# Last projection of the second block in split fp32r halves, with the halves made by ScalarE and VectorE

**Profiler page.** How to read it: one execution, slowest core, us unless ns; L and a number is a source line. 1 busy time by engine, 2 the same in 40 slices (tenths; PEclk the granted TensorE clock), 3 DMA queues, 4 the chain that set the end, 5 groups by cost and what they waited for, 6 DMA issues and landing times.

```text
span 460.9 us, 7321 instructions; the slowest of 8 cores (456.6 to 460.9 us)
## 1 busy us (share of the span) xinstructions
PE 453.0 (98%) x2862; PEld 395.5 (86%) x2862; DVE 219.8 (48%) x411; ACT 228.1 (50%) x415; POOL 192.5 (42%) x118
## 2 busy tenths in 40 slices
PE   8799999999999999999999999999999999999997
PEld 7688887787788779779898999999999998788785
DVE  2797553445554467566646543333333221625322
ACT  3790672633425645887327764444434742335600
POOL 0004032312424105559923869988778720012300
PEclk9899999999999999999999999999999999999999
DMA  7970463222013022213543655555555699961001
GB/s 170 273 256 0 139 187 133 82 101 91 1 70 113 1 92 99 91 48 72 203 138 91 225 187 185 183 181 186 179 189 180 183 308 339 345 232 52 0 2 46
DMA packets 22970, 65.13 MB, mean 141 GB/s; under 512 B 3100, under 2 KB 8092, under 8 KB 22936
## 3 DMA queue, kind: packets, MB, share of 16 engines
q1 hardware_dynamic: 22392, 64.40, 43.5%
q10 hardware_dynamic: 544, 0.26, 0.2%
HBM read 62.04 MB, written 0.52 MB: 136 GB/s over the span
## 4 chain that ended last, share of the span: by engine, by line
PE 92%; DVE 2%; DMA 2%; ACT 1%; issue 1%; SPq 0%; DVEq 0%
PE ps L1775 16%; PE ps L1776 15%; PE ps L1777 15%; PE ps L2261 9%; PE ps L2149 9%; PE ps L1803 3%; PE ps L1833 3%; PE ps L1982 3%; PE ps L2008 3%; PE ps L1819 3%; DMA xin<-in_x 2%; PE ps L2246 1%; PE ps L2330 1%; PE ps L1854 1%; PE ps L1958 1%; PE ps L1787 1%
## 5 line engine op out<-in xcount | busy, mean ns | idle before, releaser
L492 POOL TENSOR_TENSOR weights_a<-weights_in_a,weights_a 128x1024 fp32r<-128x1024 f32 x46 | 109.7, 2398 | 108.0 <-ACT weights_a L640 107.7
L1776 PE MATMUL ps<-xl,weights_a 128*128 128x258 f32 (+3 forms) x376 | 111.5, 297 | 0.0
L1776 PEld LDWEIGHTS ps<-xl,weights_a 128*128 128x128 f32 x376 | 71.1, 189 | 1.5
L1775 PE MATMUL ps<-xh,weights_a 128*128 128x258 f32 (+3 forms) x216 | 68.6, 318 | 0.0
L1777 PE MATMUL ps<-xh,weights_a 128*128 128x258 f32 (+3 forms) x216 | 66.3, 307 | 0.0
L640 ACT ACTIVATE weights_a<-weights_in_a 128x1024 fp32r<-128x1024 f32 x46 | 48.4, 1055 | 26.3 <-DMA weights_in_a<-in_w 26.3
L1775 PE MATMUL ps<-xl,weights_a 128*128 128x258 f32 (+1 forms) x176 | 49.8, 283 | 0.0
L1777 PE MATMUL ps<-xl,weights_a 128*128 128x258 f32 (+1 forms) x176 | 49.5, 281 | 0.0
L1186 DVE TENSOR_TENSOR split_a<-ps,split_a 128x512 fp32r<-128x512 f32 (+1 forms) x32 | 21.0, 656 | 55.2 <-ACT split_a L659 55.1
L1775 PEld LDWEIGHTS ps<-xh,weights_a 128*128 128x128 f32 x216 | 40.7, 188 | 7.1 <-issue 5.6
L1777 PEld LDWEIGHTS ps<-xh,weights_a 128*128 128x128 f32 x216 | 40.6, 188 | 2.1
(11 more groups left out here) (290 smaller groups left out, 964.8 us busy)
## 6 DMA issues: line engine op xcount, KB each, us to landing
weights_in_a<-in_w SPq DMA_DIRECT2D x70, 512.0 KB, 3.9
weights_in_b<-in_w SPq DMA_DIRECT2D x20, 512.0 KB, 4.0
weights_in_c<-in_w SPq DMA_DIRECT2D x8, 512.0 KB, 9.0
xin<-in_x SPq DMA_DIRECT2D x5, 512.0 KB, 12.0
vback<-vtok SPq DMA_DIRECT2D x4, 448.0 KB, 3.4
xin<-in_x SPq DMA_DIRECT2D x3, 384.0 KB, 10.6
weights_in_a<-in_w SPq DMA_DIRECT2D x3, 384.0 KB, 10.1
xs<-in_x SPq DMA_DIRECT2D x1, 1032.0 KB, 9.4
```

What stands on the lines that cost most here:

```text
L492: pool.tensor_tensor(wlo[s][:, :, :], wraw[s][:, :, :], whf[s][:, :, :], ALU.subtract).then_inc(sig(f"w_lo{s}"), 1)
L1775: pe.matmul(dst, whi[s][:, k, :], a, start=(n == 0), stop=False)
L1776: pe.matmul(dst, whi[s][:, k, :], z, start=False, stop=False)
```

**Timings so far.**

- time, median of 2 runs: 460.76 us (460.45 to 461.07)
- profiled execution: 462.66 us, its span on the slowest core 460.9 us (cores: 456.6 to 460.9)
- TensorE matmul busy: 453.0 us (98%)
- TensorE weight load busy: 395.5 us (86%)
- VectorE / ScalarE / GpSimd busy: 219.8 / 228.1 / 192.5 us
- granted TensorE clock: 1.000 on seven cores, 0.996 on core 1
- chain that ended last: PE 92%, DVE 2%, DMA 2%, ACT 1%

**Computes.**

```python
def swa_sink_mixer(x, ln_g, w_in, q_norm_g, sinks, w_out, k_band, v_band, cos, sin):
    h = rmsnorm_2(x, ln_g)
    q, z = jnp.split(h @ w_in, 2, axis=-1)
    q = partial_rope(rmsnorm_2(q, q_norm_g), cos, sin)
    ...
        s = einsum(qb, kb) * scale, masked
        m = jnp.maximum(jnp.max(s, axis=-1, keepdims=True), sink)
        p = jnp.exp(s - m)
        denom = jnp.sum(p, axis=-1, keepdims=True) + jnp.exp(sink - m)
        o = jnp.einsum("bkgqc,bckd->bqkgd", p / denom, vb)
    ...
    return (o * jax.nn.silu(z)) @ w_out          # 1024 x 1024 weights, fp32

x = x + swa_sink_mixer(...)
```

**Patch.** The four weight pairs of the output projection and `y2` are each split in two fp32r halves. ScalarE writes the high halves of the weights to unused columns of `xh` and `xl` (eight activations of 128x1024), VectorE subtracts them in place (eight operations of 128x1024). For each group g ScalarE rounds the gated output to `y2_hi` and VectorE subtracts it into `y2_lo` (128x256 each). Each plain fp32 product of the last projection becomes three fp32r products. Some semaphores are merged into the two step counters, and two small constants (`wnr`, `identr`) move to other addresses. The diff, cut:

```diff
+            def output_weights_high(n):            # ScalarE
+                b = B_OUT3 + 2 * n
+                s = PAIR_SLOT[b]
+                sc.wait_ge(sig(f"pair_in{s}"), 32 * PAIR_TURN[b])
+                for m in range(2):
+                    sc.activation(out_hi[n][:, m], raw[s][:, m], ACT.Copy).then_inc(sig("out_w_hi"), 1)
+
+            def output_high(g):
+                cs = slice(2 * g, 2 * g + 2)
+                sc.wait_ge(*marked(f"y2_raw{g}"))
+                sc.activation(y2_hi[:, cs, :], y2[:, cs, :], ACT.Copy).then_inc(*mark(f"y2_hi{g}"))
...
+            output_weights_high(0)
             sink_exp(0)
             query_read(1, 1)
             query_square(1)
+            output_weights_high(1)
             query_norm(1)
...
             sink_exp(1)
             gate_read(0)
             band_copy(0)
+            output_weights_high(2)
             query_in(1)
             gate_read(1)
             band_copy(1)
+            output_weights_high(3)
             sink_exp(2)
             gate_read(2)
             sink_exp(3)
             gate_act(0)
             gate_read(3)
             band_copy(2)
+            output_high(0)
             gate_act(1)
             band_copy(3)
+            for g in range(1, 4):
+                output_high(g)
...
+            def output_low(g):                     # VectorE
+                cs = slice(2 * g, 2 * g + 2)
+                ve.wait_ge(*marked(f"y2_hi{g}"))
+                ve.tensor_tensor(y2_lo[:, cs, :], y2[:, cs, :], y2_hi.bitcast(F32)[:, cs, :], ALU.subtract)\
+                    .then_inc(sig("y2_gated"), 1)
+
+            def output_weights_low(n, m):
+                s = PAIR_SLOT[B_OUT3 + 2 * n]
+                ve.wait_ge(sig("out_w_hi"), 2 * n + m + 1)
+                ve.tensor_tensor(pair_lo[s][:, m], raw[s][:, m], out_hf[n][:, m], ALU.subtract).then_inc(sig("out_w_lo"), 1)

             sink_max(0)
+            output_weights_low(0, 0)
             sink_sum(0)
             sink_max(1)
             query_sum(1)
             query_rotate(1)
             sink_sum(1)
             band_copy(0)
+            output_weights_low(0, 1)
+            output_weights_low(1, 0)
             band_copy(1)
+            output_weights_low(1, 1)
             sink_max(2)
+            output_weights_low(2, 0)
             sink_sum(2)
+            output_weights_low(2, 1)
             sink_max(3)
+            output_weights_low(3, 0)
             sink_sum(3)
+            output_weights_low(3, 1)
             band_out(0)
             band_copy(2)
+            output_low(0)
             band_out(1)
             band_copy(3)
+            output_low(1)
             band_out(2)
+            output_low(2)
             band_out(3)
+            output_low(3)
...
-                    ins = pe.matmul(bank(use, slice(0, 2 * P)), tokens[:, k, :], raw[s][:, :, k, :],
-                                    start=(k == 0 and not adds), stop=(k == KC - 1), skip_group_check=adds)
+            def output_product(n, k):              # TensorE
+                if k == 0:
+                    pe.wait_ge(sig("out_w_lo"), 2 * n + 2)
+                pe.wait_ge(sig("y2_gated"), k // 2 + 1)
+                dst, high, low = ...
+                pe.matmul(dst, y2_hi[:, k, :], high, start=False, stop=False, skip_group_check=True)
+                pe.matmul(dst, y2_hi[:, k, :], low, start=False, stop=False, skip_group_check=True)
+                ins = pe.matmul(dst, y2_lo[:, k, :], high, start=False, stop=(k == KC - 1), skip_group_check=True)
...
                 for n in range(4):
-                    own_pair(B_OUT3 + 2 * n, f"f{n}", y2, k, k + 2, True)
+                    output_product(n, k)
+                    output_product(n, k + 1)
```

More of the change, by code:

```diff
@@ L160 @@
 VECTOR_STEPS = (
-    "late_ready halo_key acc_done mk_raw mv_raw mk_sum mq_norm0 mq_norm1 mk_norm "
-    "k2_raw k2_norm k2_rot k2_own win_ready q2_sum0 q2_rot0 v2_raw q2_sum1 q2_rot1").split()
+    "rest_sum late_ready halo_key acc_done acc_lo mk_raw mv_raw mk_sum mq_norm0 mq_norm1 mk_norm "
+    "k2_raw k2_norm k2_rot k2_own win_ready q2_sum0 q2_rot0 v2_raw q2_sum1 q2_rot1 "
+    "y2_raw0 y2_raw1 y2_raw2 y2_raw3").split()
 SCALAR_STEPS = (
-    "mk_sq mq_sq0 mq_sq1 mq_r mv_r mk_r mv_in "
-    "r_own k2_sq k2_r q2_sq0 q2_r0 k2_other q2_in0 q2_sq1 q2_r1 v2_in q2_in1 z2_raw0 z2_raw1").split()
+    "rest_square acc_hi mk_sq mq_sq0 mq_sq1 mq_r mv_r mk_r mv_in "
+    "r_own k2_sq k2_r q2_sq0 q2_r0 k2_other q2_in0 q2_sq1 q2_r1 v2_in q2_in1 z2_raw0 z2_raw1 "
+    "y2_hi0 y2_hi1 y2_hi2 y2_hi3").split()
 def unit(u):
@@ L209, in build @@
         xv, xw = at("xv", 0, [KC, S], F32), at("xw", 32, [KC, S], F32)
-        whi, wraw, wlo, whf, raw = [], [], [], [], []
+        whi, wraw, wlo, whf, raw, pair_lo = [], [], [], [], [], []
         values = []
@@ L223, in build @@
                 raw.append(block_in[:, s])
+                pair_lo.append(split[:, s])
         xin = at("xin", 96, [KC, S], F32)
@@ L287, in build, with out_homes @@
         h2, h3 = xv[:, :, 0:BAND], xw[:, :, 0:OWN]
-        wnr, identr = xh[:, 0, BAND:2 * BAND], xh[:, 1, BAND:BAND + P]
+        y2_hi, y2_lo = at("y2_hi", 104.25, [KC, P], F32R), at("y2_lo", 139, [KC, P], F32R)
+        wnr, identr = at("wnr", 108.25, [BAND], F32R)[:, :], at("identr", 109.25, [P], F32R)[:, :]
+        def out_homes(x, y):
+            two = lambda t, a: t[:, :, a:a + 2 * P].rearrange("p k (m c) -> p m k c", m=2)
+            return two(x, 2 * P), two(x, 6 * P), two(y, P), two(y, 5 * P)
+        out_hi, out_hf = out_homes(xh, xl), out_homes(xh.bitcast(F32), xl.bitcast(F32))
         qt, qsq = at("qt", E0 + 9, [2 * KC, 64], F32), at("qsq", E0 + 13, [KC, 64], F32)
@@ L806, in rest_hi @@
                                   scale=vec[:, V_G1 + k:V_G1 + k + 1]).then_inc(sig("rest_hi"), 1)
-                sc.activation(xsr[:, :, :], xin[:, 0:4, FIRST_COLS:], ACT.Square).then_inc(sig("rest_square"), 1)
+                sc.activation(xsr[:, :, :], xin[:, 0:4, FIRST_COLS:], ACT.Square).then_inc(*mark("rest_square"))
             def values_out(j):
@@ L848, in _ @@
                 values_out(j)
-            sc.activation(acc_hi[:, :], acc[:, :], ACT.Copy).then_inc(sig("acc_hi"), 1)
+            sc.activation(acc_hi[:, :], acc[:, :], ACT.Copy).then_inc(*mark("acc_hi"))
             values_hi(0)
@@ L1359, in rest_lo @@
                     tokens_lo(k, slice(FIRST_COLS, S), done="rest_lo")
-                ve.wait_ge(sig("rest_square"), 1)
+                ve.wait_ge(*marked("rest_square"))
                 ve.tensor_reduce(acc[:, FIRST_COLS:], xsr[:, :, :].rearrange("p k t -> p t k"), AX, ALU.add)\
-                    .then_inc(sig("rest_sum"), 1)
+                    .then_inc(*mark("rest_sum"))
             def tokens_sum(k):
@@ L1369, in tokens_sum @@
                 if k == 4:
-                    ve.wait_ge(sig("rest_sum"), 1)
+                    ve.wait_ge(*marked("rest_sum"))
                 part = slice(0, FIRST_COLS if k < 4 else S)
@@ L1423, in _ @@
                                          ALU.subtract))
-            ve.wait_ge(sig("acc_hi"), 1)
-            ve.tensor_tensor(acc_lo[:, :], acc[:, :], acc_hi.bitcast(F32)[:, :], ALU.subtract).then_inc(sig("acc_lo"), 1)
+            ve.wait_ge(*marked("acc_hi"))
+            ve.tensor_tensor(acc_lo[:, :], acc[:, :], acc_hi.bitcast(F32)[:, :], ALU.subtract).then_inc(*mark("acc_lo"))
             values_step(0)
@@ L1726, in band_out @@
                 is_in(is_out)
-                ve.sem_inc(sig("y2_gated"), 1)
+                ve.sem_inc(*mark(f"y2_raw{g}"))
+            def output_low(g):
[7 more added lines that the diff above has]
+                ve.tensor_tensor(pair_lo[s][:, m], raw[s][:, m], out_hf[n][:, m], ALU.subtract).then_inc(sig("out_w_lo"), 1)
             sink_max(0)
+            output_weights_low(0, 0)
             sink_sum(0)
@@ L2187, in _ @@
             keys(0, 0)
-            pe.wait_ge(sig("acc_lo"), 1)
+            pe.wait_ge(*marked("acc_lo"))
             for a in range(2):
@@ L2248, in band_block, with own_pair @@
                 filled(ins, use)
-            def own_pair(b, use, tokens, first=0, last=KC, gated=False):
-                s, adds = PAIR_SLOT[b], use[0] == "f"
-                for k in range(first, last):
+            def own_pair(b, use, tokens):
+                s = PAIR_SLOT[b]
+                for k in range(KC):
                     if k == 0:
                         pe.wait_ge(sig(f"pair_in{s}"), 32 * PAIR_TURN[b])
[L2257 to L2260, removed]
+                        open_bank(use)
                     ins = pe.matmul(bank(use, slice(0, 2 * P)), tokens[:, k, :], raw[s][:, :, k, :],
-                                    start=(k == 0 and not adds), stop=(k == KC - 1), skip_group_check=adds)
-                if last == KC:
-                    filled(ins, use)
+                                    start=(k == 0), stop=(k == KC - 1))
+                filled(ins, use)
```

(10 more changed lines are left out.)

**Outcome.** About level: a run takes 0.49% less time than it did.

Beside each other the kernel before took 462.26 us (median of 25 executions) and the changed one 460.03 us (median of 26). The ratio after to before is 0.9951, with a 95% interval of 0.9938 to 0.9965. Applied to the 460.76 us measured first, that is 458.5 us: 2.3 us less. The comparisons leave disturbed executions out.

A forecast was written before the change was run, and what follows sets the result against it. The prediction took TensorE to bound the end: 2.6 us gained on the output products less 0.45 us for a new gap, about 2.2 us less, gave 458.6 us, range 457.3 to 460.6 us.

The forecast's parts named there:

- TensorE bounds the end without a gap: Last 20 us: TensorE's matmuls follow each other without a gap; only the last copy and the store come behind.
- Three matmuls at 0.1166 us, so 11.2 us for all and 2.6 us gained: Output projection: 32 fp32 products, 13.83 us, become 11.2 us at the convolution's fp32r step; 2.6 us leave the path.
- A new gap of 0.45 us ahead of the third group's scores: ScalarE's third pair of roundings, ending about 423.3 us, delays the query copy that TensorE's scores wait for; 0.45 us charged.
- The last group's halves are ready 2.1 us after its values: Gated output, last group: halves ready some 2.1 us after its values, while TensorE has 2.8 us of other products; no wait.
- The other side: Scores chain of several groups: inserted VectorE and ScalarE work makes four gaps of 0.7 us and more, giving about 461.5 us.

**Why the prediction was right, and where its terms were off.**

The cause: the change made the 32 output products cheaper on TensorE, the engine that bounds the end, and the added work cost 0.05 us. Each was one plain fp32 product of 0.432 us; now it is three fp32r matmuls of 0.120 us. On every core the stretch from the residual transposes to the last copy fell from 18.16 to 15.85 us, and the stretch ahead of it, from the first key projection of the last stage on, with nearly all the added work, grew by 0.05 us in the mean of the cores. With the added work kept and the products put back to fp32, the last stretch was 18.16 us again on all eight cores, and the one ahead 60.51 to 60.57 us against 60.46 to 60.51 us before the change. That settles it: the 2.3 us are TensorE's.

- *TensorE bounds the end without a gap.* Right. The output matmuls follow each other before and after, and with one of the three products left out the stretch lost another 3.58 us.
- *Three matmuls at 0.1166 us, so 11.2 us for all and 2.6 us gained.* Mis-sized: they ran at 0.120 us on every core, 11.52 us together, and 2.31 us were gained. This term of the sum was 0.3 us too large. The step had been read from the convolution's output projection on one core. That stage runs at 0.117 us on some cores and at 0.120 us on others; the output projection was at 0.120 us on all. Neither the waits before each product (taken out: 15.84 or 15.85 us) nor the low half of the weights in two separate runs (the high half, one run, read in its place: the same) sets the step; what does is open.
- *A new gap of 0.45 us ahead of the third group's scores, since ScalarE's third pair of roundings comes before the query copy.* This step failed: the gap is 0.01 us. The pair was laid behind the end of ScalarE's copy of the probabilities, at twice 1.06 us, so that the query copy would start 2.12 us after that end. In the trace of core 1 the pair takes 2.00 us together and begins 0.1 us before that copy is over, and the query copy begins 0.1 us before the pair is. It starts 1.79 us after that end, where it started 1.69 us after it while it waited for TensorE: it slips by 0.10 us and not by 0.43 us. Nor were the scores waiting for it alone. Before the change it ended at 423.46 us and the weight loads of TensorE's work ahead of the scores (the turn, its transposes of the probabilities) at 423.47 us; the slip of 0.10 us moved the scores from 0.88 to 0.89 us behind the start of that turn.
- *The last group's halves are ready 2.1 us after its values, with 2.8 us of other products in between, so no wait.* Right. On core 1 the values' matmuls gave way to products at 448.41 us, the low half was ready at 450.27 us (it starts at 449.85 us and takes 0.42 us), 1.86 us later, and the chunks that read it follow 24 matmuls, 2.88 us, after 448.41 us. With two products instead of three, 1.92 us stand between, and a wait of 0.26 us appears.
- *The other side, four gaps in the scores' chain of 0.7 us and more.* It did not come, but it was nearer than the total tells. VectorE's subtractions delayed and stretched GpSimd's last division by 2.1 us against TensorE. The division ends at 437.13 us and the first weight load of the turn that reads it is at 437.18 us; before the change these were 436.82 and 438.98 us. What reached TensorE is the turn's 0.91 instead of 0.87 us. With 0.05 us left, more work on VectorE ahead of that division would probably lengthen the kernel; no run here tried it.

The predicted total, 458.6 us, is so near the 458.5 us measured because two errors cancel, which is luck: the gain on the products was 0.3 us smaller than forecast, and the cost of the added work 0.4 us smaller.

**What to carry to other kernels.**

Where one engine runs without a gap to the end, price the change by that engine's instruction count times its step, and read the step on several cores: it can differ by 3% for the same instructions. Work put into another engine's idle time is charged by the time at which its last result is needed, not by its length; find what the bounding engine does meanwhile before adding a gap. VectorE and GpSimd can hold each other back even when both have time to spare (a division of 1.89 us took 2.78 us here), so look at the slack of the result that the bounding engine reads next: 2.1 us of it were used up, and the total did not show it. Before reading a difference of a few tenths of a per cent from medians, sort the executions by the clocks of their cores: here a mean clock of 0.996 on one core came with 1.7 us more, three quarters of what the change brings.

**What the runs showed of the hardware that was not expected.**

**GpSimd and VectorE shut each other out for whole instructions.** A division on GpSimd (128x1024) takes 1.89 us alone. Where VectorE's subtraction of two SBUF operands begins at 428.58 us and lasts 1.20 us, the division that begins at 428.75 us takes 2.78 us: it ends 1.75 us after the subtraction does, nearly its whole length alone. The other way round, VectorE's subtraction that starts at 419.24 us while a division runs from 418.83 to 420.72 us takes 2.56 instead of 1.22 us and ends 1.08 us after the division, and a 128x4 operation of VectorE at 430.95 us takes 0.60 instead of 0.16 us, ending 0.02 us after the division. With the subtractions of the weights left out, all four divisions take 1.89 us. VectorE's maximum over PSUM beside a division is not slowed (1.22 us at 429.69 us). The Trainium skill, "SBUF — State Buffer", section "SBUF: two separate sides", calls the pair of ports that the two share an exclusive lock, which whichever starts first holds for the whole instruction, and counts a VectorE instruction with two SBUF inputs among those that take it against a GpSimd operation that reads SBUF, as the division does. By that rule, the trace agrees in both orders. It cost TensorE 0.04 us on core 1 and no more on the others, as the slowed division still ended at 437.13 us, just ahead of the 437.18 us at which TensorE's weight load took its result.

**The step of equal fp32r matmuls differs from core to core.** In the convolution's output projection of the changed kernel's profiled execution, the timeline of core 1 has

```profile
357.24 0.28 PE L1828 MATMUL ps<-xl,weights_b 128*128 128x256 f32 x1
...
377.52 0.28 PE L1829 MATMUL ps<-xh,weights_b 128*128 128x256 f32 x1
```

and that of core 5

```profile
355.38 0.28 PE L1828 MATMUL ps<-xl,weights_b 128*128 128x256 f32 x1
...
375.11 0.28 PE L1829 MATMUL ps<-xh,weights_b 128*128 128x256 f32 x1
```

Both are 169 steps of the same instructions: 20.28 us (0.1200 us each) and 19.73 us (0.1167 us each), at a granted clock of 1.00 on both. Cores 0, 4 and 7 lie between, at 0.119 us. Core 1 had 0.1167 us in the profile before, so the core alone does not set it. What chooses the step, and why the output projection had 0.120 us everywhere, stays open.

**An early loss of clock on one core.** In the profile before, core 1 was busy on TensorE for only 1.99 us between 10 and 15 us and then had a clock of 0.72 from 15 to 20 us; with two products instead of three, core 5 shows the same (2.10 us, then 0.72). Each has a mean clock of 0.996 over the span. On core 1 the last stage began 1.86 us later than after the change, nearly as much as the change itself brings. It comes with and without the change: in executions where some core has a mean clock of 0.996 the kernel before took 462.73 us instead of 461.04 us, and the changed one 460.30 us instead of 458.61 us. Between executions of the same kind the difference is 2.4 us both times; as the two kernels were not timed beside each other for these figures, the 2.3 us at the top stand.
